# Down matrices of a mixture of experts issued by ScalarE on its own DMA queue

## The chip, the cores and the metric

One core of a Trainium2 chip runs the whole program. The metric is the device time of one execution in microseconds (us), as the median over several executions; lower is better.

## What is computed

The program is one inference step of a decoder with two layers, all in float32. Each layer has three token mixers on 512 prompt tokens and 8 x 4 new tokens, an output projection, and a mixture of experts. Only the mixture matters here. Each of the 544 tokens goes to 2 of 32 experts:

```python
def expert_mix(t, gates, w1, w3, w2):
    hid = jax.nn.silu(jnp.einsum('nd,edf->nef', t, w1)) * jnp.einsum('nd,edf->nef', t, w3)
    return jnp.einsum('nef,efd->nd', hid * gates[..., None], w2)
```

An expert has two "up" matrices, w1 and w3 (1024 x 256), and one "down" matrix, w2 (256 x 1024), of 1 MB each, so a layer reads 96 MB of weights for its experts.

## The kernel before, in words

The program is written engine by engine, with semaphores by hand. SyncE (SP) issues nearly all large transfers on one hardware queue, GpSimd (POOL) gathers and scatters token rows on a software queue, TensorE (PE) multiplies, ScalarE (ACT) and VectorE (DVE) take the products out of PSUM.

Before the experts, the router writes for each expert a list of up to CAP = 64 rows. The experts then run one after the other, and PE works through this order for expert k: `up(k + 1)` (L1625, 32 matmul instructions in the profile, sum over 1024 for w1 and w3 together), `rows_across(k + 2)` (L1613, turns the gathered rows of a later expert), `down(k)` (L1645, 8 matmul instructions), `hidden_across(k + 1)` (L1634, turns the hidden values). ACT does, for each expert, `silu(k + 1)` (L1055), `result_out(k)` (L1065, takes the down product out of its bank and so frees the bank for POOL's scatter of it) and `hidden_out(k + 1)` (L1059). DVE multiplies the two halves of the hidden values (L2258) and applies the gain to the turned rows (L2255). POOL gathers the rows three experts ahead (L806) and scatters the results (L810).

There are four homes for weights, so expert e uses home e % 4: three in the tile `ring`, and one split over the tiles `work` (up) and `proj_raw` (down). `up_home` and `down_home` name them. The first four experts are loaded before the stage begins. After that SP's program sets the order: for each k it waits until `up(k + 1)` is done and issues the two up matrices of expert k + 5 (`up_load`, L705), then waits until `down(k)` is done and issues the down matrix of expert k + 4 (`down_load`, L708). All of this stands in SP's one queue, in this order. Behind the last down matrix SP issues, in layer 0, two loads for the next layer's input projection (L658), and in layer 1 a gain (L750); when all rows are stored it reads the results back (L757).

The loop of SP takes four experts a turn, the loops of PE, ACT and DVE take EUN = 12 a turn with a written-out rest of 8. The semaphores `up_full[e % 4]` and `down_full[e % 4]` tell PE that a home is loaded.

Of the kernel before, what the change touches and what calls it, by code (L numbers as in the profile page):

```python
# [40 lines left out]
NE, NG, DE, CAP = 32, 4, 256, 64  # L41
# [216 lines left out]
def build(nc, ins, outs, consts_at, h_rows, y_rows):  # L258
    c_dram = ins["consts"]
    ctx = ExitStack()  # L260
    with ctx:
# [157 lines left out]
        def lasting(name):  # L419
            keep[name] = ctx.enter_context(nc.semaphore(name))  # L420
            return keep[name]
# [11 lines left out]
        aside = lasting("aside")  # L433
# [77 lines left out]
        A0, V0 = len(a_jobs), len(v_jobs)  # L511
        STORES = 7
        EUN = 12
        ELOOP = NE // EUN * EUN

        def a_bank(n):
            return psum[n % 4]

        def v_bank(n):
            return psum[4 + n % 4]  # L520
# [15 lines left out]
        def layer_of(ap, L):  # L536
            names = "abcdefg"[:len(ap.shape) - 1]
            pat = " ".join(names)
            return ap[bass.ds(L, 1)].rearrange(f"o {pat} -> (o {names[0]}) {pat[2:]}" if len(names) > 1 else "o a -> (o a)")
# [49 lines left out]
        def expert_src(L, e):  # L589
            w1 = layer_of(ins["w1"], L)[bass.ds(e, 1)].rearrange("o (p k) f -> (o p) (k f)", k=KT)  # L590
            w3 = layer_of(ins["w3"], L)[bass.ds(e, 1)].rearrange("o (p k) f -> (o p) (k f)", k=KT)
            w2 = layer_of(ins["w2"], L)[bass.ds(e, 1)].rearrange("o (p f) d -> (o p) (f d)", f=2)
            return w1, w3, w2
# [6 lines left out]
        def down_home(e):  # L600

            slot = (E_AT, None, E_AT + 1, E_AT + 2)[e % 4]
            return proj_raw[:, 8192:10240] if slot is None else ring[:, slot % 3 * SLOT + 4096:slot % 3 * SLOT + 6144]
# [29 lines left out]
        def _(sp):  # L633
# [39 lines left out]
            for L in range(DEPTH):  # L673
                s = of_layer[L]
# [28 lines left out]
                def up_load(e, k):  # L703
                    for i, src in enumerate(expert_src(L, e)[0:2]):
                        sp.dma_start(up_home(k)[:, 2048 * i:2048 * (i + 1)], src).then_inc(s.up_full[k % 4], 16)  # L705

                def down_load(e, k):
                    sp.dma_start(down_home(k), expert_src(L, e)[2]).then_inc(s.down_full[k % 4], 16)  # L708
# [21 lines left out]
                with sp.Fori(0, (NE - 8) // 4) as i:  # L730
                    for k in range(4):
                        sp.wait_ge(s.vec_filled, i * 8 + (V0 + 2 * (k + 1) + 2))
                        sp.sem_inc(aside, 1)
                        up_load(i * 4 + (5 + k), 5 + k)
                        sp.wait_ge(s.act_filled, i * 8 + (A0 + 2 * k + 2))
                        sp.sem_inc(aside, 1)
                        down_load(i * 4 + (4 + k), 4 + k)
                for e in range(NE - 4, NE):
                    if e + 1 < NE:
                        sp.wait_ge(s.vec_filled, V0 + 2 * (e - 3) + 2)  # L740
                        up_load(e + 1, e + 1)
                    sp.wait_ge(s.act_filled, A0 + 2 * (e - 4) + 2)
                    down_load(e, e)
                if L + 1 < DEPTH:
                    gain_load(L + 1)
                    for n, e in ((1, NE - 4), (2, NE - 2)):
# [81 lines left out]
        def _(act):  # L828
# [34 lines left out]
            for L in range(DEPTH):  # L863
                s = of_layer[L]
# [187 lines left out]
                def silu(k, rnd):  # L1052

                    act.wait_ge(s.vec_filled, rnd * (2 * EUN) + (V0 + 2 * k + 2))
                    act.activation(gate_act[k % 2], v_bank(V0 + 2 * k + 1)[:, 0:128], ACT.Silu).then_inc(s.act_gated, 1)  # L1055

                def hidden_out(k, rnd):
                    act.wait_ge(s.act_filled, rnd * (2 * EUN) + (A0 + 2 * k + 1))
                    act.activation(hidT[k % 2], a_bank(A0 + 2 * k)[:, 0:128], ACT.Copy).then_inc(s.act_drained, 1)  # L1059

                def result_out(k, rnd):
                    act.wait_ge(s.act_filled, rnd * (2 * EUN) + (A0 + 2 * k + 2))

                    act.wait_ge(rows_stored[k % 3], L * (16 * per_buffer[k % 3]) + rnd * (16 * EUN // 3) + 16 * (k // 3) + 16)
                    act.activation(rows_out[k % 3], a_bank(A0 + 2 * k + 1)[:, :], ACT.Copy).then_inc(s.act_drained, 1)  # L1065
                silu(0, 0)
                hidden_out(0, 0)
                with act.Fori(0, ELOOP // EUN) as rnd:
                    for k in range(EUN):
                        silu(k + 1, rnd)  # L1070
                        result_out(k, rnd)
                        hidden_out(k + 1, rnd)
                for k in range(NE - ELOOP):
                    if k + 1 < NE - ELOOP:
                        silu(k + 1, ELOOP // EUN)
                    result_out(k, ELOOP // EUN)
                    if k + 1 < NE - ELOOP:
                        hidden_out(k + 1, ELOOP // EUN)

                over = act.value_load(idx_cnt[0:1, 0:1], min_val=0, max_val=NTOK)  # L1080
                with act.If(over > CAP):
# [1234 lines left out]
```

## Time and profile before

| | us |
|---|---|
| median of 3 runs (1904.48 to 1914.44) | 1905.45 |
| the profiled execution, its own time | 1907.44 |
| span of the profiled execution | 1905.5 |
| PE busy | 1563.8 |
| DVE busy | 626.3 |
| ACT busy | 401.0 |
| POOL busy | 148.1 |
| expert stage of layer 0, first up product to last down product | 667.7 to 931.2 |
| expert stage of layer 1, the same | 1610.7 to 1873.8 |

Engines work beside each other, so busy times don't add up to the span. The mean granted clock of TensorE was 0.885 of full speed. The two expert stages are together more than a quarter of the span.

### The profile page before, as it was taken

To read this page: it belongs to the slowest core of one execution; us is meant where nothing else is said; L and a number is where in the kernel's file an instruction comes from. 1 tells how busy PE (TensorE), PEld (TensorE's weight loads), DVE (VectorE), ACT (ScalarE), POOL (GpSimd) and SP (SyncE) were. 2 spreads that over 40 slices of the span, in tenths; PEclk is the share of its full clock that TensorE was granted. 3 is DMA by queue.
4 is the path that set the end of the run, shared out by engine and by line. 5 is a ranking of instruction groups with operands and counts; after the bars stand their busy time and mean duration, and the time that the engine had idled before them with its cause. 6 is when DMAs were issued, how large, how long until landed. Compare 5 with 4: busy or idle time off the path is not lost. (4 is left out here: it accounts for less than half of the span.)

```text
span 1905.5 us, 31392 instructions
## 1 busy us (share of the span) xinstructions
PE 1563.8 (82%) x13036; PEld 1024.9 (54%) x13036; DVE 626.3 (33%) x1625; ACT 401.0 (21%) x967; POOL 148.1 (8%) x185
## 2 busy tenths in 40 slices
PE   6999978887859799888479999788877697988882
PEld 3476666776525455445244765667664354554451
DVE  2442245665212411111234331556651024111114
ACT  4212033330511111111222211333314111111112
POOL 0000000000000022222100000000000001222210
PEclk9999988896779799999879999988958797999997
DMA  7142110000784489999811520100017825999995
GB/s 280 46 145 80 36 37 2 2 2 20 198 273 168 184 324 387 401 399 395 294 30 46 183 78 1 37 1 2 19 23 232 286 101 205 380 392 393 400 401 198
DMA packets 96364, 337.23 MB, mean 177 GB/s; under 512 B 32636, under 2 KB 44156, under 8 KB 71532
## 3 DMA queue, kind: packets, MB, share of 16 engines
q1 hardware_dynamic: 76956, 305.79, 43.8%
q0 software_dynamic: 12464, 25.92, 4.0%
q10 hardware_dynamic: 6816, 3.67, 0.6%
q8 instruction: 98, 1.61, 0.4%
q14 instruction: 30, 0.25, 0.0%
HBM read 313.25 MB, written 37.80 MB: 184 GB/s over the span
## 5 line engine op out<-in xcount | busy, mean ns | idle before, releaser
L1625 PE MATMUL bank<-ring,proj_raw 128*64 128x256 f32 x1536 | 202.4, 418 | 45.4 <-DMA ring<-in_w 43.6
L1385 PE MATMUL bank<-ring,hT_raw 128*128 128x384 f32 (+2 forms) x768 | 227.8, 460 | 0.0
L1385 PEld LDWEIGHTS bank<-ring,hT_raw 128*128 128x128 f32 x768 | 148.3, 194 | 77.2 <-issue 3.2
L1625 PEld LDWEIGHTS bank<-ring,proj_raw 128*64 128x64 f32 x1536 | 126.3, 145 | 106.6 <-issue 58.1
L2258 DVE TENSOR_TENSOR qkv_raw<-qkv_raw,bank 128x128 f32<-128x128 f32 x64 | 18.4, 288 | 431.4 <-ACT qkv_raw L1055 431.4
L1322 PE MATMUL bank<-hT_raw,ring 128*128 128x512 f32 x288 | 128.7, 600 | 0.0
L806 POOL DMA_INDIRECT proj_raw<-h_rows,idx x64 | 61.1, 955 | 707.0 <-DVE idx L1918 435.9
L1530 PE MATMUL bank<-ring,hT_raw 128*128 128x512 f32 x256 | 113.6, 597 | 0.0
L1101 PE MATMUL bank<-work 64*64 64x64 f32 (+1 forms) x1608 | 74.7, 260 | 37.6 <-DVE work L1770 26.2
L1645 PE MATMUL bank<-ring,proj_raw 128*64 128x512 f32 x384 | 92.9, 604 | 1.3 <-issue 1.3
L1101 PEld LDWEIGHTS bank<-work 64*64 64x64 f32 (+1 forms) x1608 | 68.3, 171 | 47.1 <-DVE work L1770 29.4
L1322 PEld LDWEIGHTS bank<-hT_raw,ring 128*128 128x128 f32 x288 | 53.8, 192 | 62.2 <-issue 61.4
L1055 ACT ACTIVATE qkv_raw<-bank 128x128 f32<-128x128 f32 x64 | 17.8, 278 | 313.1 <-PE bank L1625 313.1
L1613 PEld LDWEIGHTS bank<-consts,proj_raw 64*128 64x128 f32 x512 | 61.3, 202 | 34.1 <-issue 34.1
L1625 PE MATMUL bank<-work,proj_raw 128*64 128x256 f32 x512 | 63.1, 398 | 18.1 <-DMA work<-in_w 16.8
L1613 PE MATMUL bank<-consts,proj_raw 64*128 64x64 f32 x512 | 70.1, 278 | 8.8 <-DMA proj_raw<-h_rows,idx 8.8
L1275 PE MATMUL bank<-consts,proj_raw 128*128 128x128 f32 (+2 forms) x250 | 37.7, 284 | 48.1 <-DMA proj_raw<-in_c_conv_w 43.6
L1530 PEld LDWEIGHTS bank<-ring,hT_raw 128*128 128x128 f32 x256 | 47.4, 190 | 54.1 <-issue 54.0
L810 POOL DMA_INDIRECT y_rows<-proj_raw,idx x64 | 64.6, 1009 | 145.0 <-ACT proj_raw L1059 138.0
L1065 ACT ACTIVATE proj_raw<-bank 128x512 f32<-128x512 f32 x64 | 38.2, 597 | 165.8 <-PE bank L1645 165.8
L1275 PEld LDWEIGHTS bank<-consts,proj_raw 128*128 128x128 f32 (+2 forms) x250 | 30.7, 165 | 70.8 <-issue 49.7
L1275 PE MATMUL bank<-consts,ring 96*128 96x96 f32 (+2 forms) x390 | 54.7, 306 | 11.7 <-DMA ring<-in_cache_win_k 9.3
(315 smaller groups left out, 2115.7 us busy)
## 6 DMA issues: line engine op xcount, KB each, us to landing
ring<-in_w SPq DMA_DIRECT2D x144, 1024.0 KB, 23.2
work<-in_w SPq DMA_DIRECT2D x32, 1024.0 KB, 21.8
proj_raw<-in_w SPq DMA_DIRECT2D x16, 1024.0 KB, 29.9
ring<-in_w_in SPq DMA_DIRECT2D x10, 1536.0 KB, 16.5
ring<-in_cache_win_k SPq DMA_DIRECT2D x16, 768.0 KB, 8.6
ring<-in_cache_win_v SPq DMA_DIRECT2D x16, 768.0 KB, 12.3
ring<-in_cache_win_k SPq DMA_DIRECT2D x16, 576.0 KB, 6.6
ring<-in_cache_win_v SPq DMA_DIRECT2D x16, 576.0 KB, 10.0
```

The source lines that it names most:

```text
L806: pool.indirect_dma_start(rows_in[e % 3], None, h_rows[:, :], bass.IndirectOffsetOnAxis(list_x[0:CAP, e:e + 1], 0), bounds_check=2 * NTOK ...
L810: pool.indirect_dma_start(y_rows[:, :], bass.IndirectOffsetOnAxis(list_y[:, e:e + 1], 0), rows_out[e % 3], None, bounds_check=4 * NTOK - 1 ...
L1065: act.activation(rows_out[k % 3], a_bank(A0 + 2 * k + 1)[:, :], ACT.Copy).then_inc(s.act_drained, 1)
L1101: mm = pe.matmul(bank[c:c + w, n * h:n * h + n], lhs(h, c), rhs(h, c), start=True, stop=True)
L1275: return pe.transpose(out, in_, ident[0:r, 0:r])
L1322: mm = pe.matmul(bank[:, 0:SEQ], w[:, k, :], hT[:, k, 0:SEQ], start=k == 0, stop=k == KT - 1)
L1385: mm = pe.matmul(bank[0:ROWS[t], 0:w.shape[2]], hT[:, k, 128 * t:128 * t + ROWS[t]], w[:, k, :], start=k == 0, stop=k == KT - 1)
L1530: mm = pe.matmul(bank[0:ROWS[t], :], hT[:, k, 128 * t:128 * t + ROWS[t]], w[:, k, :], start=k == 0, stop=k == KT - 1)
L1613: mm = pe.transpose(bank[:, CAP * c:CAP * c + CAP], rows_in[k % 3][:, c::KT], ident[0:CAP, 0:CAP])
L1625: mm = pe.matmul(bank[CAP * j:CAP * j + CAP, 0:256].rearrange("p (w f) -> p w f", w=2), rowsT[k % 2][:, CAP * c:CAP * c + CAP], w13[:, :, ...
L1645: mm = pe.matmul(bank[CAP * c:CAP * c + CAP, :], hidT[k % 2][:, CAP * j:CAP * j + CAP], w2[:, j, 512 * c:512 * c + 512], start=j == 0, sto ...
L2258: dve.tensor_tensor(hid[k % 2], gate_act[k % 2], v_bank(V0 + 2 * k + 1)[:, 128:256], ALU.mult).then_inc(s.vec_drained, 1)
```

## The change

SP no longer issues the down matrices of experts 4 to 31, and no longer waits for `down(k)` in order to do so. ACT issues them, on its own hardware queue. The wait isn't needed on ACT: `result_out(k)` already waits for the product `down(k)`, which is the last reader of the place that the down matrix of expert k + 4 fills, and the issue stands behind `hidden_out(k + 1)` in ACT's program. The down matrices of experts 0 to 3, all up matrices and everything else stay on SP.

```diff
@@ SP
                         sp.wait_ge(s.vec_filled, i * 8 + (V0 + 2 * (k + 1) + 2))
                         sp.sem_inc(aside, 1)
                         up_load(i * 4 + (5 + k), 5 + k)
-                        sp.wait_ge(s.act_filled, i * 8 + (A0 + 2 * k + 2))
-                        sp.sem_inc(aside, 1)
-                        down_load(i * 4 + (4 + k), 4 + k)
                 for e in range(NE - 4, NE):
                     if e + 1 < NE:
                         sp.wait_ge(s.vec_filled, V0 + 2 * (e - 3) + 2)
                         up_load(e + 1, e + 1)
-                    sp.wait_ge(s.act_filled, A0 + 2 * (e - 4) + 2)
-                    down_load(e, e)
@@ ACT
+                def down_load(e, k):
+
+                    act.dma_start(down_home(k), expert_src(L, e)[2]).then_inc(s.down_full[k % 4], 16)
                 silu(0, 0)
                 hidden_out(0, 0)
                 with act.Fori(0, ELOOP // EUN) as rnd:
                     for k in range(EUN):
                         silu(k + 1, rnd)
                         result_out(k, rnd)
                         hidden_out(k + 1, rnd)
+                        down_load(rnd * EUN + (k + 4), k + 4)
                 for k in range(NE - ELOOP):
                     if k + 1 < NE - ELOOP:
                         silu(k + 1, ELOOP // EUN)
                     result_out(k, ELOOP // EUN)
                     if k + 1 < NE - ELOOP:
                         hidden_out(k + 1, ELOOP // EUN)
+                    if k + 4 < NE - ELOOP:
+                        down_load(ELOOP + k + 4, k + 4)
```

SP's program in the loop over the experts, before (-) and with the change; a row with `in_w` is a load of expert matrices, x2 the two up matrices of one expert:

```order
 L705 DMA work<-in_w 128x2048 x2
-L735 REGISTER_ALU
-L708 ISA
-L708 DMA ring<-in_w 128x2048
 L732 REGISTER_ALU
 L705 ISA
 L705 DMA ring<-in_w 128x2048 x2
-L735 REGISTER_ALU
-L708 DMA proj_raw<-in_w 128x2048
 L732 REGISTER_ALU
```

The up matrices of one expert now stand directly behind those of the expert before it.

ACT's program in the same loop before: L1065 is `result_out`, L1059 `hidden_out`, L1055 `silu`.

```order
L1064 REGISTER_ALU [waits act_filled_0]
L1065 ACTIVATE proj_raw<-bank 128x512 [waits rows_stored0]
L1058 REGISTER_ALU
L1059 ACTIVATE proj_raw<-bank 128x128 [waits act_filled_0]
L1054 REGISTER_ALU
L1055 ACTIVATE qkv_raw<-bank 128x128 [waits vec_filled_0]
```

The same piece with the change, where these three are L1060, L1054 and L1050:

```order
L1059 REGISTER_ALU [waits act_filled_0]
L1060 ACTIVATE proj_raw<-bank 128x512 [waits rows_stored0]
L1053 REGISTER_ALU
L1054 ACTIVATE proj_raw<-bank 128x128 [waits act_filled_0]
L1064 ISA
L1064 DMA ring<-in_w 128x2048
L1049 REGISTER_ALU
L1050 ACTIVATE qkv_raw<-bank 128x128 [waits vec_filled_0]
```

One issue stands between `hidden_out` and the next `silu`, with no wait of its own.

## Rows read from the trace of the kernel before

**Rows 1.** The page, section 2: GB/s in 40 equal slices of the span

```profile
GB/s 280 46 145 80 36 37 2 2 2 20 198 273 168 184 324 387 401 399 395 294 30 46 183 78 1 37 1 2 19 23 232 286 101 205 380 392 393 400 401 198
```

**Rows 2.** Stretches: us, busy of PE, PEld, DVE, ACT, POOL, then PEclk, DMA share, GB/s

```profile
570.00:580.00 10.00, 7.71 (x134) 6.35 (x135) 2.25 (x8) 1.09 (x2) 0.00 (x0) 0.83 1.02 420
...
680.00:740.00 60.00, 60.00 (x424) 32.23 (x425) 8.61 (x18) 9.11 (x26) 17.52 (x18) 1.00 1.02 383
740.00:910.00 170.00, 141.45 (x939) 83.45 (x937) 18.60 (x38) 19.82 (x57) 36.68 (x38) 0.95 1.02 397
910.00:930.00 20.00, 17.85 (x123) 9.97 (x120) 2.25 (x5) 3.13 (x9) 2.15 (x3) 1.00 0.69 267
```

**Rows 3.** The chain that ended last, part of layer 1's expert stage: start, us, what

```profile
1760.30 5.47 PE bank L1625 x32
...
1766.44 29.80 DMA ring<-in_w
```

**Rows 4.** Waits of PE from 660 to 945: us in total, times, longest

```profile
PE bank L1625 <- DMA ring<-in_w: 20.0, 14, 2.5
PE bank L1625 <- DMA work<-in_w: 10.0, 5, 2.5
```

**Rows 5.** L1645 (down) from 660 to 940: all that its engine waited for

```profile
  issue: 19.6, 66
```

**Rows 6.** Timeline of layer 0's last experts; up products of experts 28 to 31

```profile
895.60 0.80 SPq L705 DMA_DIRECT2D ring<-in_w  x2
...
898.81 3.84 PE L1625 MATMUL bank<-ring,proj_raw 128*64 128x256 f32 x32
...
907.34 3.84 PE L1625 MATMUL bank<-work,proj_raw 128*64 128x256 f32 x32 [1.54 <-DMA work<-in_w]
...
915.09 3.85 PE L1625 MATMUL bank<-ring,proj_raw 128*64 128x256 f32 x32 [0.75 <-DMA ring<-in_w]
...
922.84 3.85 PE L1625 MATMUL bank<-ring,proj_raw 128*64 128x256 f32 x32 [0.75 <-DMA ring<-in_w]
```

**Rows 7.** Last down issue of each layer, its time to landing, layer 1's last up product

```profile
905.58 0.33 SPq L708 DMA_DIRECT2D ring<-in_w  x1
...
ring<-in_w SPq DMA_DIRECT2D x1, 1024.0 KB, 22.1
...
1847.87 0.33 SPq L708 DMA_DIRECT2D ring<-in_w  x1
...
ring<-in_w SPq DMA_DIRECT2D x1, 1024.0 KB, 22.6
...
1865.43 3.85 PE L1625 MATMUL bank<-ring,proj_raw 128*64 128x256 f32 x32 [1.02 <-DMA ring<-in_w]
```

**Rows 8.** Timeline: ACT and PE around one expert while PE never waits

```profile
737.70 0.33 PE L1634 MATMUL bank<-consts,qkv_raw 128*128 128x128 f32 x1
...
737.81 0.60 ACT L1065 ACTIVATE proj_raw<-bank 128x512 f32<-128x512 f32 x1 [2.62 <-PE bank L1645]
...
738.31 0.27 ACT L1059 ACTIVATE proj_raw<-bank 128x128 f32<-128x128 f32 x1
...
741.85 0.28 ACT L1055 ACTIVATE qkv_raw<-bank 128x128 f32<-128x128 f32 x1 [3.27 <-PE bank L1625]
...
742.16 0.29 DVE L2258 TENSOR_TENSOR qkv_raw<-qkv_raw,bank 128x128 f32<-128x128 f32 x1 [5.53 <-ACT qkv_raw L1055]
...
744.62 0.33 PE L1634 MATMUL bank<-consts,qkv_raw 128*128 128x128 f32 x1
```

**Rows 9.** DMA issues from 700 to 900: count, KB each, median us to landing

```profile
ring<-in_w SPq DMA_DIRECT2D x54, 1024.0 KB, 27.1
...
proj_raw<-h_rows,idx POOLq DMA_INDIRECT x24, 7.1
```

**Rows 10.** Issue instructions: ns min/median/max, start of first and last, forms

```profile
L708 SPq DMA_DIRECT2D ring<-in_w x16: 332/1487/2951, 703.3 to 870.8; - x16
...
L1049 ACTq DMA_DIRECT2D h_rows<-proj_raw x4: 346/400/458, 646.7 to 1590.6; - x4
```

## The prediction

> **What bounds the kernel now.** I read the slices of the page first. Twice there is a plateau near 400 GB/s [rows 1], the two expert stages, and the change touches nothing outside them. The stretches of layer 0 split the stage in three [rows 2]. From 680 to 740 PE is busy for all of 60 us: it lives on the four experts loaded ahead, while the DMA engines are already full (share 1.02). From 740 to 910 PE is busy for 141 of 170 us and the DMA engines are still full. After 910 the transfers run out. So from about 680 on the DMA engines never rest, and PE eats up its lead and then goes at their pace. The chain of waits says it again: one up product, then 30 us of transfer, then the next [rows 3]. A load takes 30 us only because it stands behind what was asked for earlier; 30 us at 397 GB/s are 12 MB, four experts' weights. The waits name what PE is short of: up matrices, 19 times, 30 us in all [rows 4], while the down products never waited for a transfer, and their idle time is all issue [rows 5]. The down matrices are therefore early enough now. What decides the end of the stage is the landing of the last up matrices.
>
> **The change part by part.**
>
> *Removed from SP.* 28 waits and 28 issues per layer. The waits held nothing back: down(k) ends before up(k + 2), for which SP waits next. The issues took 1.5 us at the median and 2.95 at most [rows 10], because the queue was deep; but an up matrix issued 1 to 3 us earlier into a backlog of 30 us lands no earlier. Price: 0. Its cover is the full share of rows 2; if that were gone, it would be a gain of at most 3 us a layer, at the first expert that waits.
>
> *Added to ACT.* One issue per expert, 28 a layer, at 0.40 us by the only issues of ACT's queue [rows 10], or up to 2.95 if it stalls as SP's did. It stands behind hidden_out, which ended at 738.58, and the next silu began at 741.85 [rows 8]: 3.27 us of idle, in the part where PE never waits. Even the 2.95 fits, and behind the silu there are 2.2 us more until PE wants its result at 744.62 (2.77 less 0.28 of silu and 0.29 of multiply). Price: 0. Later, when PE waits for weights, ACT has more idle time still.
>
> *Moved in time.* SP issued the down matrix when down(k) ended; ACT issues it after result_out and hidden_out, 0.8 us later [rows 8]. It isn't wanted for four experts. Price: 0.
>
> *Moved between queues.* This is the term that counts. In one queue the matrices are fetched in the order of the issues, which is the order in which PE wants them: the down matrices of 30 and 31 come behind the up matrices of 31. Rows 7 show it: the last down matrix was issued at 905.58 and landed 22.1 us later, at 927.7, though the up matrices of 31, issued at 895.60, were there for the product at 922.84 [rows 6]. So 2 MB came in the 4.9 us behind the last up matrices, under the product that these had released. In layer 1 the last down matrix landed at 1847.87 + 22.6 = 1870.5, 5.0 us after the last up product began at 1865.43 [rows 7].
>
> With its own queue a down matrix no longer stands behind 6 to 8 MB of up matrices. If the DMA engines serve the queues in turn, it lands some 5 us after its issue, by 2.5 us a MB and half the rate. Down matrices then run three or four experts ahead of need, and every MB that is ahead is a MB by which the up matrices are late. Since the engines are full throughout, what has landed by the end of up(31)'s load is all that was asked for: the down matrices of 30 and 31 included, issued some 28 and 21 us before. So the last up matrices land when the last down matrix did before: 927.7 instead of 922.8 in layer 0, 1870.5 instead of 1865.4 in layer 1. **That is 4.9 + 5.0 = 9.9 us**. The 2 MB that used to be hidden under the last products stand in front of them.
>
> Whether queues are served in turn shows in the row gathers: on POOL's queue they land in 7.1 us, beside weights that take 27.1 [rows 9]. It isn't behind SP's backlog. That ACT's queue fares the same is my inference.
>
> The Trainium skill, page "DMA: Bandwidth & Descriptors", section "Queues, rings and completion order", says each DMA engine takes the rings that have work in round robin, a packet at a time; by that rule the term is as worked out. The same page, section "Issuing engines are not separate DMA queues", says spreading issues over engines only saves the sequencer's issue time; by that the sum would be 0, and this is the first rival.
>
> *The last experts.* A second term follows. PE needs 6.92 us an expert when nothing is late (the hidden values are turned at 737.70 and at 744.62, rows 8). After up matrices 28 have landed, three experts' up matrices (6 x 2.45 us), the down matrix of 31 (2.45), up to 2.0 of that of 30, and some 0.8 of row traffic remain: 18 to 20 us until the last landing. PE needs 3 x 6.92 = 20.8 us from up(28) to up(31). So at the very end PE is the slower one, by 0.8 to 2.8 us. I take 1.7 a layer, the middle, **3.4 in all**; the lower end is 0, if up(28) isn't released as late as I think. Before, these three took 24.0 us (898.81 to 922.84, rows 6), so PE could hide nothing of the kind.
>
> Sum: 9.9 + 3.4 = 13.3 us. Bounds of these two terms: 9.9 and 15.5. The down product of 30 follows up(31) at once as before, and the rest of the layer only shifts.
>
> *Unknown.* What two hardware queues together do to the rate, no row shows. The nearest rows are 420 GB/s in the stretch at 570, one queue without row traffic, and 383 at 680, two queues with much row traffic [rows 2]. Against 397 that is +6% and -4%, or -15 and +9 us on 250 us of a layer. I take no change, since row traffic explains most of the difference.
>
> The profiled execution took 1907.44, 2.0 above the median of 1905.45. 1907.44 + 13.3 = 1920.7; held against the median this is **1918.7 us**, slower by 0.7%.
>
> **The rivals.**
>
> *Order of arrival, or nothing (16%).* The DMA engines take requests nearly as they come, whatever queue they are from, or the two queues' shares happen to keep the old order. For it: both queues feed the same 16 engines. Against it: the gathers' 7.1 us. Then nothing moves that matters: 1905.5.
>
> *Two queues keep the engines fuller (14%), faster.* If gaps between transfers of one queue are filled by the other, each transfer of SP's queue is a little quicker. It has to pay back 6.65 us in 250 us a layer, so it decides from a rate 2.7% higher, 408 GB/s instead of 397. At 420 it gives 2 x 15 = 30 us: 1905.45 + 13.3 - 30 = 1888.8. For it: 420 was seen. Against it: that was without row traffic, and the share is already 1.02. Of its 14% I put 10 beyond 0.5% faster.
>
> *Two queues disturb each other (9%).* The rate falls by 1 to 2%, 2.5 to 5 us a layer: 1923.7 to 1928.7. For it: the lower rate at 680 with more row traffic. Against it: PE's faster pace there brings more row traffic for each MB of weights, which explains it.
>
> *ACT stalls (3%).* If an issue on ACT takes over 5.5 us (3.27 and 2.2 of slack), each microsecond more delays the hidden values and with them PE, 28 times a layer: 1 us more is up to 56 us, 1961 to 1975. Against it: 0.33 to 0.46 us at ACT's own issues, and its queue holds one or two transfers.
>
> **How the numbers follow.** My forecast has 58%. A measurement of this kernel can tell about 0.5%, 9.5 us, from no change; the forecast's lower bound of 9.9 lies just above it, so I give it 46% slower by more and 12% within. With 8 and 3 from the last two rivals slower is 57%. Within 0.5%: 12, 16 of the first rival, 4 of the second: 32%. Faster: 10 and 1 for what I haven't seen, 11%. The range reaches down to 1899, into the fuller-engine case, and up to 1926, into the disturbed one; left out are some 8% below and 8% above.
>
> **What would show it.** Right: down matrices land in 4 to 10 us on ACT's queue instead of 27; SP's up issues stall less; waits for up matrices begin before 740, nearer 720; the last up product begins 5 to 7 us later in each layer, and nothing comes behind it but the next layer's loads; down products still never wait. GB/s from 740 to 910 stays at 397 within 1%. Wrong: down matrices that still take over 20 us (order of arrival), a rate of 408 or more, idle time of ACT that turns into issue, or a last up product at 922.8 in spite of early down matrices, which would mean that the engines weren't full.

## The result and the profile after

| | before | changed |
|---|---|---|
| median (lowest to highest), us | 1906.58 (1901.61 to 1917.03), 8 runs | 1923.18 (1914.84 to 1926.88), 8 runs |
| ratio, 95% interval | | 1.0078 (1.0055 to 1.0102) |
| profiled execution, span | 1905.5 | 1924.3 |

The change makes the kernel slower by 0.8%, which is 14.9 us (10.5 to 19.4); the two medians themselves lie 16.6 us apart. The forecast was 13.3 us more than before, 0.7%, or 1918.7 us.

The DMA engines are as full as they were. (Line numbers shift with each edit: the up product is L1625 in the kernel before and L1627 here, the down product L1645 and L1647.) These are the stretches of layer 0 in the changed kernel, the ones of [rows 2] (columns: us, busy time of PE, PEld, DVE, ACT and POOL, PEclk, DMA share, GB/s):

```profile
680.00:740.00 60.00, 55.13 (x381) 29.93 (x377) 6.85 (x14) 8.06 (x23) 15.40 (x16) 0.94 1.01 385
740.00:910.00 170.00, 140.87 (x927) 81.23 (x929) 18.60 (x38) 19.80 (x57) 37.38 (x38) 0.94 1.01 395
910.00:930.00 20.00, 19.00 (x135) 10.51 (x131) 2.94 (x6) 3.13 (x9) 2.07 (x3) 1.00 0.72 256
```

The rate is 395 GB/s where it was 397. PE, which never paused from 680 to 740 before, now loses 5 us there, and from 910 to 930 it is busy for 19.0 us instead of 17.85: it is short of work sooner and has more left at the end. The first wait for up matrices stands in the timeline at 722, where before PE ran on until 745:

```profile
727.36 5.71 PE L1627 MATMUL bank<-ring,proj_raw 128*64 128x256 f32 x32 [4.87 <-DMA ring<-in_w]
```

(It takes 5.71 us instead of 3.85; the granted clock of this stretch is 0.94 of full speed, before it was 1.00.) The waits of PE from 660 to 950, against [rows 4], are fewer and longer, 34.7 us where there were 30.0:

```profile
PE bank L1627 <- DMA ring<-in_w: 27.9, 11, 5.3
PE bank L1627 <- DMA work<-in_w: 6.8, 2, 4.2
```

The DMA issues from 700 to 900, against [rows 9] (count, KB each, median us to landing):

```profile
ring<-in_w SPq DMA_DIRECT2D x32, 1024.0 KB, 26.5
ring<-in_w ACTq DMA_DIRECT2D x17, 1024.0 KB, 10.4
...
proj_raw<-h_rows,idx POOLq DMA_INDIRECT x23, 8.4
y_rows<-proj_raw,idx POOLq DMA_INDIRECT x23, 9.1
```

A down matrix now lands 10 us after its issue, and it isn't wanted for some 30. Those are MB that run ahead. The end of layer 0's stage, against [rows 6], shows what the up matrices pay for it:

```profile
906.84 3.84 PE L1627 MATMUL bank<-ring,proj_raw 128*64 128x256 f32 x32
...
913.77 3.85 PE L1627 MATMUL bank<-work,proj_raw 128*64 128x256 f32 x32
...
921.76 3.84 PE L1627 MATMUL bank<-ring,proj_raw 128*64 128x256 f32 x32 [1.00 <-DMA ring<-in_w]
...
928.68 3.85 PE L1627 MATMUL bank<-ring,proj_raw 128*64 128x256 f32 x32
```

The up product of expert 28 begins at 906.84 instead of 898.81, that of expert 31 at 928.68 instead of 922.84. The product of expert 30 still waits, 1.00 us, for its matrices. Only the last one has no wait ahead of it: it follows its predecessor by 6.92 us, PE's own pace. Its second matrix was issued at 904.16 and landed 23.4 us later, at 927.6, about 1 us before the product began (DMA issues, window 904.3 to 904.5):

```profile
ring<-in_w SPq DMA_DIRECT2D x1, 1024.0 KB, 23.4
```

The stage's first up product begins at 666.69 here and at 667.7 before, so I take from here on the **stage length**, from the start of the first up product to the start of the last. It doesn't contain what other parts of the program do, which scatters by several us between executions.

| stage length, us | layer 0 | layer 1 | both, against before |
|---|---|---|---|
| before | 255.1 | 254.8 | |
| changed | 262.0 | 261.3 | +13.4 |

The rest of the 18.8 us between the two spans lies outside the stages: 5.4 of them from the start of layer 0's last up product to the start of layer 1's first (693.2 us instead of 687.8). A second profile of the same kernel (below) doesn't have them.

### The profile page after: what moved, and what is told of

It reads as the page before. It is cut to its first block and busy times, and to the rows that moved or that the text cites. A ratio compares the mean times of both kernels' runs of the same rounds, so it can differ in the third digit from the quotient of the medians.

```text
span 1924.3 us, 31334 instructions
## 1 busy us (share of the span) xinstructions
PE 1574.5 (82%) x13036; PEld 1030.0 (54%) x13036; DVE 626.9 (33%) x1625; ACT 401.0 (21%) x967; POOL 147.8 (8%) x185
## 5 line engine op out<-in xcount | busy, mean ns | idle before, releaser
L1627 PE MATMUL bank<-ring,proj_raw 128*64 128x256 f32 x1536 | 203.6, 420 | 55.9 <-DMA ring<-in_w 53.9
L1627 PEld LDWEIGHTS bank<-ring,proj_raw 128*64 128x64 f32 x1536 | 127.7, 146 | 117.1 <-issue 67.5
L1103 PE MATMUL bank<-work 64*64 64x64 f32 (+1 forms) x1608 | 70.6, 250 | 37.6 <-DVE work L1772 26.2
L1647 PE MATMUL bank<-ring,proj_raw 128*64 128x512 f32 x384 | 92.9, 604 | 1.3 <-issue 1.3
L1103 PEld LDWEIGHTS bank<-work 64*64 64x64 f32 (+1 forms) x1608 | 64.4, 162 | 47.0 <-DVE work L1772 29.5
L1050 ACT ACTIVATE qkv_raw<-bank 128x128 f32<-128x128 f32 x64 | 17.7, 277 | 326.7 <-PE bank L1627 326.7
L1627 PE MATMUL bank<-work,proj_raw 128*64 128x256 f32 x512 | 66.1, 412 | 16.8 <-DMA work<-in_w 15.6
L1060 ACT ACTIVATE proj_raw<-bank 128x512 f32<-128x512 f32 x64 | 38.2, 597 | 165.8 <-PE bank L1647 165.8
L924 ACT ACTIVATE proj_raw<-bank 128x384 f32<-128x384 f32 (+2 forms) x48 | 21.5, 457 | 203.6 <-PE bank L1387 203.5
## 6 DMA issues: line engine op xcount, KB each, us to landing
ring<-in_w ACTq DMA_DIRECT2D x42, 1024.0 KB, 10.2
proj_raw<-in_w ACTq DMA_DIRECT2D x14, 1024.0 KB, 10.3
```

Source lines behind the costliest of these rows:

```text
L924: act.activation(proj[0:ROWS[t], t, c:c + n], bank[0:ROWS[t], 0:n], ACT.Copy).then_inc(s.act_drained, 1)
L1103: mm = pe.matmul(bank[c:c + w, n * h:n * h + n], lhs(h, c), rhs(h, c), start=True, stop=True)
L1627: mm = pe.matmul(bank[CAP * j:CAP * j + CAP, 0:256].rearrange("p (w f) -> p w f", w=2), rowsT[k % 2][:, CAP * c:CAP * c + CAP], w13[:, :, ...
L1647: mm = pe.matmul(bank[CAP * c:CAP * c + CAP, :], hidT[k % 2][:, CAP * j:CAP * j + CAP], w2[:, j, 512 * c:512 * c + 512], start=j == 0, sto ...
```

## The experiments

Three readings are to be told apart. *Order*: down matrices land ahead of up matrices that PE wants first. *Second queue*: every transfer on ScalarE's queue costs a little. *ScalarE's issue*: it holds up ScalarE's own work. The first four kernels ran on one chip and share its runs of the kernel before (median 1907.15, 25 runs), the last three on one chip too (median 1909.32, 27 runs).

| kernel | ratio, 95% interval | in us | stages, us | both, against before |
|---|---|---|---|---|
| only the last two on ACT | 1.0056 (1.0031 to 1.0080) | +10.7 | 260.9, 260.1 | +11.1 |
| one queue, swapped | 1.0084 (1.0053 to 1.0114) | +16.0 | 258.9, 260.8 | +9.8 |
| last two back on SP | 1.0057 (1.0029 to 1.0084) | +10.9 | 259.4, 259.2 | +8.8 |
| ACT for experts 4 to 15 | 1.0014 (0.9990 to 1.0038) | +2.7 | 255.5, 256.2 | +1.8 |
| ACT for experts 4 to 27 | 1.0020 (0.9994 to 1.0046) | +3.8 | 256.3, 257.3 | +3.7 |
| all on ACT, last four later | 1.0026 (0.9997 to 1.0055) | +5.0 | 256.4, 257.5 | +4.0 |
| changed kernel again | 1.0069 (1.0039 to 1.0098) | +13.2 | 260.6, 260.7 | +11.4 |

The column "in us" is the ratio less one, times the median of before; an interval of 0.25% either way is 5 us. The medians themselves differ, from the first row to the last, by 12.6, 17.3, 12.2, 3.5, -0.4, 5.1 and 10.6 us. The stages of the same kernel came out at +13.4 in one profile and +11.4 in another, so 2 us in the last column tell nothing.

### Only the last two down matrices on ScalarE

```diff
@@ the kernel before, SP
-                    sp.wait_ge(s.act_filled, A0 + 2 * (e - 4) + 2)
-                    down_load(e, e)
+                    if e < NE - 2:
+                        sp.wait_ge(s.act_filled, A0 + 2 * (e - 4) + 2)
+                        down_load(e, e)
@@ ACT, in the written-out rest
+                    if k in (2, 3):
+                        down_load(ELOOP + k + 4, k + 4)
```

> Of the down matrices only those of experts 30 and 31 are issued by ScalarE, all others by SyncE as in the kernel before. Theory (order): the time is lost because down matrices land ahead of up matrices that PE wants first; here 2 MB of them move in front of the last up matrices, 4.9 us a layer, so the last up product begins near 927.7 in layer 0 instead of 922.8 and the time is 10 us above the kernel before (range 7 to 13). Rival (each transfer on a second queue costs something, 13.4 us spread over 56 transfers, 0.24 us each): only 4 of 56 are left, so 1 us above the kernel before. Rival (ScalarE's issue holds up its own work): also 1 us.

Four transfers of 56 on the second queue bring 10.7 us (5.9 to 15.3). Up to expert 28 the stage is that of before, and then the up matrices come late (timeline, layer 0, up products of 28 to 31):

```profile
898.91 3.85 PE L1631 MATMUL bank<-ring,proj_raw 128*64 128x256 f32 x32
909.96 5.45 PE L1631 MATMUL bank<-work,proj_raw 128*64 128x256 f32 x32 [4.04 <-DMA work<-in_w]
920.17 3.85 PE L1631 MATMUL bank<-ring,proj_raw 128*64 128x256 f32 x32 [1.61 <-DMA ring<-in_w]
927.96 3.85 PE L1631 MATMUL bank<-ring,proj_raw 128*64 128x256 f32 x32 [0.79 <-DMA ring<-in_w]
```

The last product begins at 927.96; I had expected 927.7. A cost per transfer, or per issue, would have given 1 us, which is outside the interval.

### One queue, with the order swapped

```diff
@@ the kernel before, SP
                 for e in range(NE - 4, NE):
-                    if e + 1 < NE:
+                    if e + 1 < NE - 1:
                         sp.wait_ge(s.vec_filled, V0 + 2 * (e - 3) + 2)
                         up_load(e + 1, e + 1)
                     sp.wait_ge(s.act_filled, A0 + 2 * (e - 4) + 2)
                     down_load(e, e)
+                up_load(NE - 1, NE - 1)
```

> All down matrices stay on SyncE and its one queue, but the up matrices of expert 31 are issued behind the down matrices of 30 and 31 instead of before them. Theory (order): the same 4.9 us a layer as with ScalarE, with no second queue at all: 10 us above the kernel before (7 to 13), last up product near 927.7 in layer 0. Rivals (second queue's cost per transfer, ScalarE's issue): nothing of theirs is here, so 0.

ScalarE issues nothing here, there is no second queue of weights, and the kernel is slower by 16.0 us (10.1 to 21.7). The wait stands where the order puts it, ahead of the last up product and nowhere else:

```profile
910.81 3.84 PE L1626 MATMUL bank<-ring,proj_raw 128*64 128x256 f32 x32 [0.76 <-DMA ring<-in_w]
923.53 5.42 PE L1626 MATMUL bank<-ring,proj_raw 128*64 128x256 f32 x32 [5.73 <-DMA ring<-in_w]
```

5.73 us where there were 0.75: 5.0 more, for 2 MB. (The stage began 3.1 us earlier in this execution, hence 923.5 and not 927.) The stages grew by 9.8 us, as expected. The time, 16.0, lies outside the expected 7 to 13, though its interval reaches down into it. Part of the rest stands behind the last product's start, where the stage length doesn't see it. The granted clock in the ten microseconds around that product was 0.66 of full speed, after PE had stood idle for 5.73 us; in the kernel before it was 1.00 there:

```profile
920.00:930.00 10.00, 6.46 (x38) 3.87 (x40) 0.29 (x1) 0.28 (x1) 0.00 (x0) 0.66 0.11 43
```

The last up product took 5.42 us in layer 0 and 5.66 in layer 1 instead of 3.85: 3.4 us in both layers, which the expectation didn't have.

### The last two back on SyncE

```diff
@@ the changed kernel, SP, behind the loop that ends with up_load(31)
+                for e in range(NE - 2, NE):
+                    sp.wait_ge(s.act_filled, A0 + 2 * (e - 4) + 2)
+                    down_load(e, e)
@@ ACT
-                    if k + 4 < NE - ELOOP:
+                    if k + 4 < NE - ELOOP - 2:
```

> ScalarE issues the down matrices of experts 4 to 29, SyncE those of 30 and 31, behind the up matrices of 31. My prediction's simple form (only the last two matrices count): the time is that of the kernel before, 0 to 2 us above. The fuller form (down matrices run 3 to 4 MB ahead all along, so the up matrices of 28 are 8 us late when the last round begins, and PE then needs 3 x 6.92 = 20.8 us to the last up product whatever the DMA engines do): last up product near 928 as in the changed kernel, 10 to 12 us above the kernel before. Rival (cost per transfer on the second queue): 52 of 56 left, 12 us above. The last two can't be told apart here, but by the next one.

10.9 us (5.5 to 16.0): the simple form, by which only the last two matrices count, falls. The up products of 28 to 31 begin at 897.07, 903.99, 910.92 and 917.85, 6.93 us apart and without a wait. The down matrices of 30 and 31 no longer stand in front of anything, but up to 28 the up matrices had already fallen so far behind (up(28) begins 7.6 us later in its stage than before) that PE needs all of its time to make the end: the up matrices of 31 landed at 914.1, and PE came to them 3.8 us later.

### ScalarE for experts 4 to 15 only

```diff
@@ the changed kernel, SP: the loop over four experts, cut in two
-                with sp.Fori(0, (NE - 8) // 4) as i:
+                with sp.Fori(0, 3) as i:
...
+                with sp.Fori(3, 6) as i:
...
+                        sp.wait_ge(s.act_filled, i * 8 + (A0 + 2 * k + 2))
+                        sp.sem_inc(aside, 1)
+                        down_load(i * 4 + (4 + k), 4 + k)
```

SP's written-out rest has its `down_load` for every expert again, and ACT's `down_load` stands only in the first turn of its loop.

> ScalarE issues the down matrices of experts 4 to 15, SyncE those of 16 to 31 in the old order. Theory (order, both forms): the run-ahead is given up again at expert 16, when SyncE's matrices stand in order of need, so the last up product begins where it did before and the time is that of the kernel before (0, range -3 to 3). Rival (cost per transfer on the second queue): 24 of 56 transfers left, 6 us above the kernel before.

The interval is -1.9 to +7.2 us and holds both 0 and 6. The stages are sharper: +1.8 us for both layers, which the scatter between two profiles of one kernel covers. A cost of 0.24 us for each of 24 transfers would be 6.

### ScalarE for experts 4 to 27

```diff
@@ the changed kernel, SP's rest
                         up_load(e + 1, e + 1)
+                    sp.wait_ge(s.act_filled, A0 + 2 * (e - 4) + 2)
+                    down_load(e, e)
@@ ACT
-                    if k + 4 < NE - ELOOP:
-                        down_load(ELOOP + k + 4, k + 4)
```

> ScalarE issues the down matrices of experts 4 to 27 (24 of the 28), SyncE those of 28 to 31 in the old order behind its up matrices. Theory (order): when the last up matrices land, the down matrices up to 29 have landed, as in the kernel before; up(28) is late by only 1 MB, 2.5 us, so PE isn't the bound of the last three experts (2.5 + 20.8 is under the 24.0 of before). Stage length from the first to the last up product 255 to 257 us (before 255.1 and 254.8, changed kernel 262.0 and 261.3), time 0 to 4 us above the kernel before. Rival (each of ScalarE's transfers costs 0.24 us): 48 of 56 left, 11 to 12 us above the kernel before and a stage of 261.

48 of 56 transfers are on the second queue, and 3.8 us are left (-1.1 to 8.8); the 11 to 12 of a cost per transfer lie outside. So a cost in proportion to the transfers on the second queue is ruled out by this kernel and the first one together. What is left of the stages, 3.7 us, is for the larger part PE's pace (timeline, layer 0, up products of 27 to 31):

```profile
893.63 3.85 PE L1627 MATMUL bank<-ring,proj_raw 128*64 128x256 f32 x32
900.56 3.85 PE L1627 MATMUL bank<-ring,proj_raw 128*64 128x256 f32 x32
907.48 3.85 PE L1627 MATMUL bank<-work,proj_raw 128*64 128x256 f32 x32
914.41 3.85 PE L1627 MATMUL bank<-ring,proj_raw 128*64 128x256 f32 x32
921.34 3.85 PE L1627 MATMUL bank<-ring,proj_raw 128*64 128x256 f32 x32
```

Five products 6.93 us apart, none waiting for a transfer: the transfers have caught up and PE has not. The last up matrix landed 255.5 us after the first up product in both layers, 0.5 and 0.9 us later than before; the product began 0.8 and 1.7 us behind it, where it had been 0.1. I had up(28) late by 2.5 us; it was late by 4.4 and 6.0, because PE was already the slower one at up(28). That put layer 1's stage, 257.3, just outside the expected 255 to 257.

### All on ScalarE's queue, the last four issued two experts later

```diff
@@ the changed kernel, ACT
-                    if k + 4 < NE - ELOOP:
-                        down_load(ELOOP + k + 4, k + 4)
+                    if 2 <= k and k + 2 < NE - ELOOP:
+                        down_load(ELOOP + k + 2, k + 2)
```

> As the changed kernel, all 28 down matrices on ScalarE's queue, but those of experts 28 to 31 are each issued two experts later, behind the drain of expert e - 2. Theory (order): the down matrices of 30 and 31 don't land ahead of the last up matrices, or only that of 30: stage 255 to 258 us, time 0 to 6 us above the kernel before, though every transfer is on the second queue; down products wait for nothing, since 10 us to landing fit in two experts. Rival (cost of each transfer on the second queue, or of ScalarE's issues): as the changed kernel, 13 to 16 us above.

5.0 us (-0.6 to 10.5), with stages of +4.0. All 56 transfers stay on the second queue with all of ScalarE's issues; holding back four of them a layer takes the stages from +13.4 and +11.4 down to +4.0. One expectation missed: in layer 0 a down product did wait for its matrix, once.

```profile
  issue: 21.7, 65
  DMA ring<-in_w: 2.7, 1
```

These are the waits of the down products from 650 to 945, against [rows 5]. It is the very last down product of the layer:

```profile
931.18 3.28 PE L1647 MATMUL bank<-ring,proj_raw 128*64 128x512 f32 x8 [2.68 <-DMA ring<-in_w]
```

It stands behind the last up product, so the stage length leaves it out. Counted from the first up product to the end of the last down product, the two layers are 7.4 us longer than before; by the same count the changed kernel is 13.4 and 11.4 us longer in its two profiles, as by the stage length. Holding back by two experts is thus already a little late.

### The changed kernel again

> The changed kernel once more beside the two others, on the same chip: 13 to 16 us above the kernel before, stages near 262 us.

13.2 us (7.4 to 18.7), stages +11.4. From the start of layer 0's last up product to the start of layer 1's first it took 688.3 us; it was 693.2 in the first profile of this kernel and 687.8 in that of before. The 5.4 us outside the stages don't belong to the change.

## Why the prediction was right

**Removed from SP: 0.** Right. SP's issues of up matrices hardly stalled any more (at most 1.3 us from 700 to 900, median 0.36), and nothing came of it: the rate stayed.

**Added to ACT: 0.** Right. Each issue took 0.33 to 0.36 us, all 56 of them, and the next silu waited 3.27 us for PE, exactly as in [rows 8] (ACT, layer 0):

```profile
913.63 0.60 ACT L1060 ACTIVATE proj_raw<-bank 128x512 f32<-128x512 f32 x1 [2.62 <-PE bank L1647]
913.88 0.34 ACTq L1064 DMA_DIRECT2D ring<-in_w  x1
914.12 0.27 ACT L1054 ACTIVATE proj_raw<-bank 128x128 f32<-128x128 f32 x1
917.66 0.28 ACT L1050 ACTIVATE qkv_raw<-bank 128x128 f32<-128x128 f32 x1 [3.27 <-PE bank L1627]
```

**Moved between queues: 9.9 us, with 3.4 for the last experts: 13.3.** The sum was right, 13.4 and 11.4 in two profiles' stages. The two terms can also be measured apart, since the trace has the landing of each matrix. Counted from the first up product, the last up matrix landed 5.9 and 4.4 us later than before in the two layers, 10.3 in all (8.2 in the second profile). That is the first term; in layer 0 it landed at 927.6, where the prediction had 927.7. The kernels with only the order at the end changed show this term by itself, +11.1 and +9.8. The last up product then began 1.1 and 2.3 us after that landing, where it had been 0.1 in the kernel before: 3.1 us in all (3.2 in the second profile), which is the second term.

**The way to the 3.4 was wrong, and its size in part luck.** I had PE as the slower one over three experts, 20.8 us from up(28) to up(31). It took 21.8 and 23.4 us (24.0 and 23.3 in the second profile). In all four stages PE still waited for the up matrices of 30, by 0.9 to 1.4 us, and in three of the four for those of 29. Those of 30 were themselves later than before, up(30) by 7.7 and 7.6 us in its stage, and those of 31 landed only 6.0 and 4.8 us behind them. That is less than the 6.92 that PE needs, and in this last step alone it fell behind. PE's pace does rule over several experts where SyncE's queue has the last down matrices again (last two back on SP, ScalarE for 4 to 27) and where they come later (last four). With the last landing put right, 8.8 us were still there.

**One step was off in size.** I had a down matrix land some 5 us after its issue, by half the rate. It took 10.2 at the median (9.2 to 11.9). Since it is wanted some 30 us after its issue it still ran ahead, and no term hung on the difference. The half rate was right. One matrix is issued at 736.40. Up to 740.1 a single one of its packets moves, and then the packets are shared like this (DMA queues, window 740.3 to 745.4; q10 is ScalarE's queue, q1 SyncE's, q0 POOL's; packets, MB, share of the engines):

```profile
q10 hardware_dynamic: 126, 1.02, 49.8%
q1 hardware_dynamic: 121, 0.88, 42.3%
q0 software_dynamic: 119, 0.17, 8.9%
```

The three queues have equal turns by packets, and as POOL's packets are small, ScalarE's queue gets half of the bytes. This matrix landed at 747.1. Over all 56 the medians are 3.7 us from the issue to the first packet, 5.7 from there to the end of the last one and 0.8 to the landing. The estimate of 5 was near the 5.7 and lacked the 4.5 in which nothing of the matrix moves.

**The rivals.** Order of arrival is excluded: SyncE's loads still took 26.5 us, ScalarE's 10.4. The Trainium skill, "DMA: Bandwidth & Descriptors", section "Issuing engines are not separate DMA queues", states that spreading issues over engines saves only issue time. As to bandwidth this case agrees, 395 GB/s against 397. As to time it doesn't: the same bytes at the same rate took 0.8% longer, since the second queue changed which came first. The section "Queues, rings and completion order" of the same page has each DMA engine taking the rings in turn. This trace agrees: 126, 121 and 119 packets in the stretch above. Fuller engines and engines that disturb each other both needed another rate; the rate moved by 0.5%, at the edge of what two profiles can show. Over all the kernels here it is 392 to 399 GB/s from 740 to 910, and it doesn't go with the loss: the one with the last four issued later has 392 with stages of +4.0, the one with only the last two on ScalarE 397 with +11.1. I can't exclude 1 to 2 us a layer of it, which would also be in the small rests of the kernels with ScalarE for experts 4 to 15 and 4 to 27.

## What to carry to other kernels

Where the DMA engines are full throughout, one queue in the order of need is a schedule, and a second queue breaks it: here what stood in the shorter queue overtook, and 2 MB that overtook delayed what was really waited for by 5 us. Ask of each transfer that is moved not whether it arrives in time, but what it arrives ahead of. If it must go on another queue, issue it as late as its landing time allows; here that gave back some 8 of 13 us, and one down product then came to wait. The single queue was still at least as good.

## What I hadn't expected of the hardware

- 1 MB on the second, nearly empty queue lands in 10.2 us (9.2 to 11.9), four times the 2.5 us that a MB takes, beside a first queue that takes 26.5. Only a factor of two is the sharing of the engines; the rest is 3.7 us before the first packet and 0.8 behind the last. The spread is small and doesn't grow along the stage. What fills the 3.7 us wasn't tried.
- The gathers and scatters on the third queue became slower when the second came in, 7.1 to 8.4 us and 7.3 to 9.1 (medians). No cost of it shows: PE waited for a gather once in layer 0, for 4.7 us, as in the kernel before (4.6).
- An issue that stands behind an activation in ScalarE's program is carried out before it: 913.88 for the issue, 914.12 for `hidden_out`, which stands ahead of it. The issue doesn't wait for the activations ahead to be done.
